# Low part of the expert's output one piece later, and the last expert's turn, combination and final norm interleaved

### What does this kernel compute?

```python
def swiglu(x, w_gate, w_up, w_down):
    h = jax.nn.silu(jnp.einsum('bsd,df->bsf', x, w_gate)) * jnp.einsum('bsd,df->bsf', x, w_up)
    return jnp.einsum('bsf,fd->bsd', h, w_down)

def moe_swiglu(x, w_router, w_gate, w_up, w_down):
    ...
    out = jnp.zeros_like(x)
    for e in range(N_EXPERTS):          # 8 experts, D 1024, D_EXPERT 3584
        out = out + combine[..., e:e + 1] * swiglu(x, w_gate[e], w_up[e], w_down[e])
    return out

    ...
        x = layer_norm(ALPHA * x + ff, ln_g[l, 1], ln_b[l, 1])
```

### Which lines change?

Between experts VectorE forms the low parts of two pieces of the next expert ahead of the low part of the output, and not of one. In the last expert the turn of the last hidden chunk goes between the two pieces of the down chunk before it, with ScalarE's rounding of it one piece earlier. The last combination's second half goes to banks 0 and 1 and does not wait. The low part of the output, the two additions and the final norm become `last_norm`, which VectorE runs inside either branch, one half of the tokens at a time, behind its read of the flag.

```diff
-            def combine(t):
+            def combine(t, bank=6):
                 for h in range(HALF):
                     ...
-                    pe.matmul(ps[:, 6 + h, :], b, yeh[:, d], start=True, stop=False)
-                    last = pe.matmul(ps[:, 6 + h, :], b, yel[:, d], start=False, stop=True)
+                    pe.matmul(ps[:, bank + h, :], b, yeh[:, d], start=True, stop=False)
+                    last = pe.matmul(ps[:, bank + h, :], b, yel[:, d], start=False, stop=True)
...
-                def down(c):
+                def down(c, pieces_of=(0, 1)):
...
-                    if c:
+                    if final and c == NC - 1:
+                        down(c - 1, (0,))
+                        turn_hid(c)
+                        down(c - 1, (1,))
+                    elif c:
                         down(c - 1)
...
-                turn_hid(NC - 1)
                 if not final:
+                    turn_hid(NC - 1)
                     pe.wait_ge(pick_ok, j + 2)
                     gather()
                 down(NC - 1)
                 if final:
                     pe.wait_ge(ye_ok, j * 2 + 2)
                     pe.wait_ge(wT_ok, j + 1)
                     combine(0)
-                    pe.wait_ge(comb_ok, j * 2 + 2)
-                    combine(1)
+                    combine(1, 0)
...  (ScalarE)
+                    if final and n == PER_EXPERT - 1:
+                        round_hid(j, NC - 1)
                     round_piece(expert_w, n, j)
-                round_hid(j, NC - 1)
                 if not final:
+                    round_hid(j, NC - 1)
                     round_xe(j + 2)
...  (VectorE)
+            def rest_ye(j):
+                for h in range(HALF):
+                    d = slice(h * BANK, (h + 1) * BANK)
+                    dve.wait_ge(ye_high, HALF * j + h + 1)
+                    dve.scalar_tensor_tensor(out=yel[:, d], in0=ps[:, 4 + h, :], scalar=wslot[:, 0:1],
+                                             in1=yeh[:, d].bitcast(F32), op0=ALU.mult, op1=ALU.subtract).then_inc(ye_ok, 1)
+
+            def last_norm(j):
+                rest_ye(j)
+                for t in range(TT):
+                    gathered(j, t, 6 * (1 - t))
+                    dve.wait_ge(comb_ok, j * 2 + t + 2)
+                    for h in range(HALF):
+                        last = half_rows(t, h)
+                    variance(t, last)
+                    ...
...
                     rest_piece(expert_w, PER_EXPERT, j)
-                for h in range(HALF):
-                    ...
-                if not final:
-                    for n in range(1, 3):
-                        rest_piece(expert_w, PER_EXPERT + n, j)
-                if final:
-                    for t in range(TT):
-                        gathered(j, t)
-                    dve.wait_ge(comb_ok, j * 2 + 3)
+                    rest_piece(expert_w, PER_EXPERT + 1, j)
+                    rest_ye(j)
+                    rest_piece(expert_w, PER_EXPERT + 2, j)
...
             over = dve.value_load(flag[0:1, 0:1], min_val=0, max_val=1)
+            steps = chain.n
             with dve.If(over > 0):
+                rest_ye(E - 1)
+                for t in range(TT):
+                    gathered(E - 1, t, 6 * (1 - t))
                 ...
                 expert(2 * E - 1, E - 1, final=True)
+                last_norm(2 * E - 1)
+            chain.n = steps
             with dve.Else():
-                dve.nop()
-            for t in range(TT):
-                ...
+                last_norm(E - 1)
```

More of the change, by code:

```diff
@@ L666, in turn_hid @@
                     last.then_inc(ht_ps, 1)
-                def down(c):
+                def down(c, pieces_of=(0, 1)):
                     pe.wait_ge(ht_ok, j * NC + c + 1)
-                    for q in range(2):
+                    for q in pieces_of:
                         hi, lo = (as_rows(w) for w in piece(expert_w, AT["down", c] + q, j))
@@ L1202, in rest_xe, with gathered @@
                                   ALU.subtract).then_inc(xe_ok, 1)
-            def gathered(j, t):
+            def gathered(j, t, bank=6):
                 dve.wait_ge(comb_ps, j * 2 + t + 1)
-                dve.tensor_tensor(res[:, t, :], banks(6, 2), res[:, t, :], ALU.add).then_inc(comb_ok, 1)
+                return dve.tensor_tensor(res[:, t, :], banks(bank, 2), res[:, t, :], ALU.add).then_inc(comb_ok, 1)
+            def rest_ye(j):
[12 more added lines that the diff above has]
+                    variance(t, last)
+                    dve.wait_ge(gb_in, 32 * 4)
+                    chain.link(dve.scalar_tensor_tensor(out=res[:, t, :], in0=res[:, t, :], scalar=mv[:, t, 0:1],
+                                                        in1=gb[:, 0, :], op0=ALU.subtract, op1=ALU.mult))
+                    dve.wait_ge(dev_ok, TT * 3 + t + 1)
+                    chain.link(dve.reciprocal(mv[:, t, 2:3], mv[:, t, 2:3]))
+                    for h in range(HALF):
+                        d = slice(h * BANK, (h + 1) * BANK)
+                        dve.scalar_tensor_tensor(out=res[:, t, d], in0=res[:, t, d], scalar=mv[:, t, 2:3],
+                                                 in1=gb[:, 1, d], op0=ALU.mult, op1=ALU.add).then_inc(fin_ok, 1)
             def expert(j, e, first=False, final=False):
```

### What does the profiler show before the change?

One profiled execution on the slowest core, in us unless ns is written; L12 is line 12 of the kernel. 1 busy time (PEld: TensorE's weight loads), 2 busy tenths in 40 slices (PEclk: granted clock), 3 DMA queues, 4 the chain that ended last, 5 costly groups with the idle time before them and its releaser, 6 DMA issues.

```text
span 1538.5 us, 18865 instructions
## 1 busy us (share of the span) xinstructions
PE 1485.3 (97%) x7912; PEld 1259.8 (82%) x7912; DVE 1160.8 (75%) x861; ACT 923.9 (60%) x689; POOL 7.0 (0%) x16
## 2 busy tenths in 40 slices
PE   8999999999999999999999999999999999999994
PEld 7979999989877788788788878878878878887883
DVE  4576444664455788888888898888888888988885
ACT  4444333353445477677677667767767776767771
POOL 0000000000000000000000000000000000000000
PEclk9999999999989899999999999999999999999997
DMA  9645555545501699999899989989999989998980
GB/s 323 234 144 192 191 173 190 183 164 192 191 0 56 230 356 383 318 354 377 320 352 381 371 302 364 375 317 360 370 328 351 377 326 352 357 376 315 351 326 29
DMA packets 207139, 432.75 MB, mean 281 GB/s; under 512 B 6796, under 2 KB 54372, under 8 KB 207060
## 3 DMA queue, kind: packets, MB, share of 16 engines
q1 hardware_dynamic: 205764, 427.04, 77.9%
q0 software_dynamic: 1296, 4.62, 0.9%
HBM read 430.58 MB, written 1.05 MB: 281 GB/s over the span
## 4 chain that ended last, share of the span: by engine, by line
PE 91%; DVE 5%; ACT 1%; issue 1%; DMA 0%; DVEq 0%; SPq 0%; ACTq 0%
PE ps L407 28%; PE ps L409 27%; PE ps L408 27%; PE ps L637 2%; PE ps L665 2%; DVE wl L942 1%; PE ps L566 1%; PE ps L592 1%; DVE chl L1246 1%; PE ps L578 1%; PE ps L645 1%; PE ps L646 1%; DMA raw<-in_a_w_in_dram 0%; ACT chh L901 0%; DVE arena L1039 0%
## 5 line engine op out<-in xcount | busy, mean ns | idle before, releaser
L942 DVE TENSOR_TENSOR wl<-raw,wh 128x2048 fp32r<-128x2048 f32 x357 | 814.8, 2290 | 242.3 <-ACT wh L745 241.2
L745 ACT CAST wh<-raw 128x2048 fp32r<-128x2048 f32 x357 | 682.2, 1914 | 337.8 <-PE ps L409 334.8
L407 PE MATMUL ps<-wh,parts 128*128 128x512 f32 x1480 | 584.9, 395 | 15.0 <-DVE wl L942 11.8
L409 PE MATMUL ps<-wh,parts 128*128 128x512 f32 x1480 | 576.8, 390 | 0.0
L408 PE MATMUL ps<-wl,parts 128*128 128x512 f32 x1480 | 576.0, 389 | 0.0
L407 PEld LDWEIGHTS ps<-wh,parts 128*128 128x128 f32 x1480 | 278.0, 188 | 77.7 <-DVE wl L942 15.6
L409 PEld LDWEIGHTS ps<-wh,parts 128*128 128x128 f32 x1480 | 277.8, 188 | 59.0
L408 PEld LDWEIGHTS ps<-wl,parts 128*128 128x128 f32 x1480 | 278.2, 188 | 54.5
L407 PE MATMUL ps<-chh,wh 128*128 128x256 f32 x736 | 209.4, 285 | 5.5 <-DVE wl L942 4.4
L408 PE MATMUL ps<-chl,wh 128*128 128x256 f32 x736 | 208.8, 284 | 0.0
L409 PE MATMUL ps<-chh,wl 128*128 128x256 f32 x736 | 208.8, 284 | 0.0
(11 more groups left out here) (140 smaller groups left out, 662.4 us busy)
## 6 DMA issues: line engine op xcount, KB each, us to landing
raw<-in_moe_w_gate_dram SPq DMA_DIRECT2D x104, 1024.0 KB, 7.0
raw<-in_moe_w_up_dram SPq DMA_DIRECT2D x96, 1024.0 KB, 7.1
raw<-in_moe_w_down_dram SPq DMA_DIRECT2D x88, 1024.0 KB, 6.7
arena<-in_moe_w_down_dram SPq DMA_DIRECT2D x24, 1024.0 KB, 6.6
arena<-in_moe_w_up_dram SPq DMA_DIRECT2D x16, 1024.0 KB, 7.2
raw<-in_a_w_in_dram SPq DMA_DIRECT2D x12, 1024.0 KB, 12.3
raw<-in_kv_w_dram SPq DMA_DIRECT2D x12, 1024.0 KB, 5.1
raw<-in_ffn_w_gate_dram SPq DMA_DIRECT2D x11, 1024.0 KB, 5.3
```

The costliest lines, as they stand in the source:

```text
L407: pe.matmul(out, sh, mh, start=start, stop=False)
L409: return pe.matmul(out, sl, mh, start=False, stop=stop)
L745: act.copy(wh[:, phase.split(k), :], phase.raw(k)).then_inc(high_ok, 1)
L942: dve.tensor_tensor(wl[:, s, :], phase.raw(k), wh[:, s, :].bitcast(F32), ALU.subtract).then_inc(low_ok, 1)
```

### How fast was the old version?

| | |
|---|---|
| median of 3 runs | 1535.49 us (1533.68 to 1538.57) |
| profiled execution | 1540.25 us, span 1538.5 us |
| TensorE busy | 1485.3 us (97%) |
| VectorE busy | 1160.8 us (75%) |
| ScalarE busy | 923.9 us (60%) |
| weights read | 430.58 MB, mean 281 GB/s |
| TensorE's share of the chain of waits | 91% |

### What did the forecast say?

TensorE was taken as the bound through the experts. Boundaries, 11 to 13 us, plus 1.4 + 2.2 + 3.9 = 7.5 us behind them, gave 18.8 to 20.5 us off: about 1515.5 us, range 1510.5 to 1522.

### Did it help?

New time over old: 0.9855, so faster.

| | before | after |
|---|---|---|
| median | 1535.59 us (4 runs, 1533.68 to 1538.57) | 1514.02 us (4 runs, 1513.14 to 1514.44) |
| ratio | | 0.9855, 95% interval 0.9839 to 0.9871 |
| profiled execution, span | 1540.25 us, 1538.5 us | 1513.14 us, 1511.3 us |

A forecast was written before the change was run, and what follows sets the result against it.

The forecast's parts named there:

- four terms: Boundaries between experts 11 to 13 us, last expert's turn 1.4, second addition's wait for TensorE 2.2, branch 3.9.
- first term: At the seven boundaries between experts: TensorE's waits for a weight's low part vanish, with some pipeline refilling, 11 to 13 us.
- seven waits between experts: TensorE's 1.6 us wait at each expert boundary, 11.3 us in all, should vanish; with refilling 11 to 13 us.
- The third piece in time: Between experts: the third weight piece, behind the output's low part, should end about half a microsecond before TensorE wants it.
- strongest way to no gain: Third piece late, TensorE waiting as long as before, and branch's fetch not hidden: only 3.6 us left, 1532 us.
- The turn in the last expert: Turn between the last expert's two down pieces takes away TensorE's 1.4 us wait for the hidden low part.
- The second combination and the branch: Behind the last expert: combination under first half's norm saves 2.2 us; branch where VectorE is idle saves 3.9 us.
- rest of the chain behind the last expert: Behind the last expert: apart from the second addition's wait and the branch, the norm's chain stays unchanged.

### Why was the prediction right, and where its sizes were off?

The prediction was 1515.5 us with a range of 1510.5 to 1522 us; the median is 1514.02 us against 1535.59 before. The direction and the mechanisms of its four terms came as forecast. The gain that they sum up to, 18.8 to 20.5 us, was too small: 21.6 us were measured. Two terms were sized short, and 0.74 us between the two profiles stood in none. (The 18.8 takes the 11.3 us of the trace for the first term; with the 11 us written in the prediction it is 18.5.)

**The main cause: seven waits between experts.** The prediction said that VectorE, by forming the output's low part ahead of the second weight piece, made TensorE stand at each of the seven boundaries between experts, and that the other order would end this: 11 to 13 us. The main cause of the measured gain is this one moved line: with it alone put back the kernel took 1527.65 us, 13.6 us more than the changed one, and the seven waits of 1.6 us came back. The step was right and its size short by 0.6 to 2.6 us: from one expert's scaled output to the next it takes 1.93 us less, of which the waits' column shows 1.62. That column counts from the modelled end of the last product. On either side of the product that waited, at 1394.57, the kernel before has

```profile
1392.34 0.39 PE L408 MATMUL ps<-wl,parts 128*128 128x512 f32 x1
1392.56 0.39 PE L409 MATMUL ps<-wh,parts 128*128 128x512 f32 x1
...
1394.90 0.39 PE L408 MATMUL ps<-wl,parts 128*128 128x512 f32 x1
```

Between TensorE's products here lie 0.23 us from start to start, and across the wait 2.01 us, 1.78 us too many; the first product behind it takes 0.10 us more than its share (0.33 to the next start), and the next ones hundredths. The distance of starts is the price, not the idle time.

**The third piece in time.** The prediction held that the third weight piece, now behind the output's low part, would still end half a microsecond ahead of TensorE, and named a miss there as the strongest way to no gain. It did not miss: in the changed kernel's trace it ends some 0.9 us ahead. That the order is bounded on this side too was shown by moving the output's low part one place further, behind the third piece: 1525.55 us, with TensorE waiting about 1.27 us for it at each boundary. What counts is the moment at which TensorE wants each part; putting the weights ahead at any depth is not better.

The Trainium skill's page "Perfetto Trace Analysis", section "Optimization Strategy", says to find the gaps on the contended engine and what it waits for, and then to make those dependencies start sooner; it adds that a gap which keeps repeating can mean too few buffers. The first half is this change. For the second the runs here show another cause: no buffer was added, and putting back VectorE's old order between experts alone brought all seven gaps of 1.6 us back.

**The turn in the last expert.** Forecast: 1.4 us. With the turn alone put behind both down pieces again the wait of 1.4 us returned and one execution took 1515.52 us, 1.5 us more. The step was right, and its size again a little short: from the seventh expert's scaled output to the eighth's the changed kernel takes 3.54 us less than before, of which 1.93 belong to the boundary and 1.6 to the turn; with the turn put back this stretch was 1.65 us longer than in the changed kernel.

**The second combination and the branch.** Forecast: 2.2 us because the second combination runs under the first half's norm, and 3.9 us because the branch comes where VectorE is idle. Both idle times are gone from the trace. With the second combination back in its old banks and behind its old wait, the kernel took 1514.58 us in one execution and its tail was as short, 17.7 us from the last scaling of the output to the end. So it is not the banks that earn the 2.2 us; that the interleaving of VectorE's work does is read from the traces, as no run put the old order back by itself. With the branch put behind the first addition 2.60 us of idle time appeared, and with a wait for the addition ahead of it 3.85 us (1515.44 and 1516.39 us in one execution each); the same tail was then 20.33 and 21.56 us long. So the branch's price is real, and the change hides all of it.

**What the sum lacked in the tail.** The prediction took the rest of the chain behind the last expert to be unchanged. From the start of the first addition on that held: 20.39 us to the end before and 14.25 after, 6.14 less, against 6.12 for the two idle times. What it missed stands ahead of that addition: the first combination took 1.23 us from its first product to the addition, and 1.97 us before. So the tail from the last scaling to the end fell by 6.88 us. The combination's products in the trace of before:

```profile
1516.14 0.65 PE L645 MATMUL ps<-chh 128*128 128x512 f32 x1 [2.22 <-DVE chl L1246]
...
1516.59 0.63 PE L646 MATMUL ps<-chl,chh 128*128 128x512 f32 x1
...
1517.02 0.63 PE L645 MATMUL ps<-chh 128*128 128x512 f32 x1
```

They stand 0.43 us apart, those of after 0.23. Of the 22.0 us between the profiles, then, 13.5 belong to the boundaries, 1.6 to the turn, 2.2 to the second combination, 3.95 to the branch and 0.74 to the clock granted to TensorE in the first combination (1.2 GHz nearly throughout before, 2.4 GHz after). The last is rather luck of the two profiled executions than a gain of the change: among kernels with the same instructions for TensorE the clock fell at different products, or at none.

### What carries over to other kernels?

Where one engine feeds a saturated one from a single queue, list for each of its pieces when it can start and when it is wanted, and order them by the second; a piece whose source is not ready makes all that stand behind it late. Price a repeated wait by the distance between the starts of the instructions on its two sides. Put a branch where its engine would wait anyway, and with no wait ahead of it that does not have to be there.

### What did the runs show of the hardware?

The granted clock of the last combination is not the same from profile to profile. Two stretches, the first combination before and after, in the table by stretches (us; busy time and instructions of TensorE, weight loads, VectorE, ScalarE and GpSimd; granted clock; DMA share; GB/s):

```profile
1516.10:1518.10 2.00, 1.93 (x4) 1.02 (x4) 0.00 (x0) 0.92 (x1) 0.00 (x0) 0.56 0.02 4
```

```profile
1495.80:1497.30 1.50, 1.48 (x6) 1.24 (x7) 0.25 (x1) 0.28 (x1) 0.00 (x0) 1.00 0.00 0
1497.30:1499.00 1.70, 1.05 (x3) 0.32 (x1) 1.67 (x3) 1.01 (x1) 0.00 (x0) 0.50 0.05 14
```

In both TensorE had stood 2.22 us by the waits' record. Before, the combination ran at 1.2 GHz nearly from its start; after, at 2.4 GHz, and the clock fell within the second combination. With the turn's wait put back, as in the kernel before, all eight products ran at 2.4 GHz, so that wait alone does not decide. Nor does TensorE's own work: in kernels that differ from the changed one only in VectorE's order, and in which TensorE had again stood 2.22 us, the distance from one product to the next rose from 0.23 to 0.43 us behind the third product (the output's low part behind the third weight piece), behind the fifth (the branch behind the first addition), or at none of the eight (the same with a wait ahead of the branch; the output's low part ahead of the second weight piece). What decides where the clock falls stays open. The Trainium skill's page "TensorE: Matmul & The Clock Gate", section "Wait — 56ns, not 53.3ns?", gives 426.7 ns between the starts of 512-column products at the lower clock and 215.7 at the higher. The rows here have 0.43 us, which agrees, and 0.23 us, slightly more than the Trainium skill's figure.

The branch on the flag, with the read of the flag ahead of it, costs VectorE 3.8 to 4.0 us. In the chain of waits of the kernel before most of it is one piece:

```profile
1523.69 0.07 DVEq L1261
1523.76 2.91 issue
```

The compare itself takes 0.07 us, and then nothing is recorded for 2.91 us; in the kernel with the branch behind the first addition and a wait ahead of it, it is 2.82 us. In this stretch of the kernel before the instruction queues moved one block of 0.02 MB and one of 0.01 MB; in the changed kernel, in VectorE's idle 4.19 us that hold the branch, it was one of 0.01 MB alone. The trace does not say for which engine a block is. The Trainium skill's page "Runtime: NRT & Kernel Launch", section "Instruction fetch mechanics", says that a taken branch to a target outside the fetched window has to wait for a fetch of that page; the 2.91 us, with a block moved in them, agree with that, though no run here took the fetch away by itself. What the runs do show is that this time counts from where the sequencer is free: with the branch behind the first addition and no wait between, 1.23 of its 3.83 us ran under the addition, and with the wait none did.
